# A two-layer hybrid decoder trunk on one core: injection weights in 192 columns, activations requested tile by tile, picked dots fetched eight slots ahead

**Profiler page.** The page is one execution under the profiler, slowest core; times in us unless marked ns, Lnnn a source line. Parts: engine busy times, 40 slices in busy tenths (PEclk is TensorE's granted clock), DMA queues, the critical chain, the costliest instruction groups (busy, mean ns, idle before and its releaser), DMA issues. The chain is left out here.

```text
span 4838.9 us, 54395 instructions
## 1 busy us (share of the span) xinstructions
PE 4470.8 (92%) x21288; PEld 3636.9 (75%) x21288; DVE 2704.9 (56%) x4831; ACT 1729.9 (36%) x2157; POOL 706.4 (15%) x564
## 2 busy tenths in 40 slices
PE   5699988899999999988988998889999999999998
PEld 4578767667888888766766876767778888887776
DVE  6544244437755532799874523353676454258887
ACT  3344222333335542332323522323333455233333
POOL 0010010000000000454530201000000000035564
PEclk9899998999999999999999999899999999999999
DMA  4422223221446654887982222322234566479997
GB/s 172 157 92 88 87 80 132 96 78 64 144 144 190 211 189 166 316 301 283 338 318 109 105 87 89 97 76 81 92 119 144 166 208 203 158 279 350 339 348 271
DMA packets 349247, 842.86 MB, mean 174 GB/s; under 512 B 31296, under 2 KB 191808, under 8 KB 333632
## 3 DMA queue, kind: packets, MB, share of 16 engines
q1 hardware_dynamic: 303936, 705.00, 41.8%
q0 software_dynamic: 45056, 134.38, 7.4%
HBM read 683.56 MB, written 151.52 MB: 173 GB/s over the span
## 5 line engine op out<-in xcount | busy, mean ns | idle before, releaser
L2171 DVE TENSOR_TENSOR ul<-u,uh 128x1024 fp32r<-128x1024 f32 x256 | 313.4, 1224 | 735.1 <-ACT uh L2099 734.3
L2028 POOL DMA_INDIRECT pick_d<-gelu_of_dots,pick x256 | 278.0, 1086 | 3001.8 <-DMA gelu_of_dots<-ge 2581.9
L2073 PE MATMUL psum<-vh,ah 128*128 128x512 f32 x1536 | 486.9, 399 | 85.1 <-DVE al L2302 85.0
L310 DVE TENSOR_TENSOR w_lo<-w,w_hi 128x1024 fp32r<-128x1024 f32 x168 | 226.8, 1353 | 603.7 <-ACT w_hi L305 602.5
L2041 PE MATMUL psum<-h_lo,uh 128*128 128x512 f32 x2048 | 516.3, 394 | 11.9 <-DVE ul L2171 11.9
L2041 PE MATMUL psum<-h_hi,ul 128*128 128x512 f32 x2048 | 508.2, 390 | 0.0
L2041 PE MATMUL psum<-h_hi,uh 128*128 128x512 f32 x2048 | 505.8, 389 | 0.0
L2073 PE MATMUL psum<-vl,ah 128*128 128x512 f32 x1536 | 479.8, 394 | 0.0
L2073 PE MATMUL psum<-vh,al 128*128 128x512 f32 x1536 | 479.5, 394 | 0.0
L2130 ACT CAST vh<-v 128x1024 fp32r<-128x1024 f32 x256 | 268.7, 1050 | 532.5 <-PE psum L2073 466.4
L2041 PEld LDWEIGHTS psum<-h_lo,uh 128*128 128x128 f32 x2048 | 381.9, 189 | 90.6 <-DVE ul L2171 13.5
(11 more groups left out here) (442 smaller groups left out, 6641.8 us busy)
## 6 DMA issues: line engine op xcount, KB each, us to landing
u<-in_peer_u SPq DMA_DIRECT2D x256, 512.0 KB, 3.7
v<-in_peer_v SPq DMA_DIRECT2D x256, 512.0 KB, 6.2
gelu_of_dots<-ge SPq DMA_DIRECT2D x256, 256.0 KB, 2.2
gates_by_group<-held SPq DMA_DIRECT2D x24, 2048.0 KB, 9.8
act<-gelu_of_dots SPq DMA_DIRECT2D x64, 768.0 KB, 7.4
gate<-gates_by_group SPq DMA_DIRECT2D x64, 768.0 KB, 9.6
w<-in_w_fm SPq DMA_DIRECT2D x12, 2048.0 KB, 8.2
w<-in_w_gate SPq DMA_DIRECT2D x12, 2048.0 KB, 8.0
```

The costliest lines, as they stand in the source:

```text
L310: v.tensor_tensor(self.shaped(self.lo[q % 2], t), self.unit_of(t, p, q), self.shaped(self.hi[q % 2], t).bitcast(F32), ALU.subtract).then_i ...
L2028: pool.indirect_dma_start(pick_d[:, c:c + 1], None, every_dot, bass.IndirectOffsetOnAxis(ap=pick[:, 1, c:c + 1], axis=0)).then_inc(m.rows_ ...
L2073: mm = nc.tensor.matmul(sum_bank(b, half), q[p][:, b * P:(b + 1) * P], w[p][:, half * W:(half + 1) * W], start=(n == 0 and x == 0), stop=( ...
L2171: v.tensor_tensor(fw(ul[r]), u[r][:], fw(uh[r]).bitcast(F32), ALU.subtract).then_inc(s["u_lo"], 1)
```

**Timings so far.**

| what | value |
|---|---|
| median of 3 runs | 4836.53 us (4829.16 to 4846.28) |
| the profiled execution: its own time, its span | 4840.8 us, 4838.9 us |
| busy share of the span: TensorE, VectorE, ScalarE, GpSimd | 92%, 56%, 36%, 15% |
| mean granted TensorE clock | 0.965 |
| TensorE busy, 2100 to 2300 us (second half of the expert stage, first layer) | 171.74 of 200 us; VectorE 187.30 |
| TensorE busy, 4400 to 4600 us (the same, second layer) | 191.65 of 200 us; VectorE 165.96 |
| VectorE waits for picked rows, both layers | 69.1 us in 47 waits |
| `v` 512 KB, `act` 768 KB, `gate` 768 KB: median from issue to landing | 6.2, 7.4, 9.6 us |

**Reference program.**

```python
def s5(...):            # 32 groups, 16 channels and 64 complex states each
    bu_re = jnp.einsum('blgc,gpc->blgp', uf, bb_re)      # injection
    bu_im = jnp.einsum('blgc,gpc->blgp', uf, bb_im)
    _, _, x_re, x_im = lax.associative_scan(combine, (ar_full, ai_full, bu_re, bu_im), axis=1)
    ...
def peer(h, wq, keys, u_tab, v_tab):    # 8 heads, the best 16 of 128*128 experts for each
    ...                                 # idx and gates from two top-k steps and a softmax
    u = u_tab[ii]
    act = jax.nn.gelu(jnp.einsum('bthkd,btd->bthk', u, hh).astype(F32)) * gg
    vv = v_tab[ii]
    return jnp.einsum('bthk,bthkd->btd', act.astype(h.dtype), vv)
```

**Change tried.** The table is turned once per group, into 128 columns; two copies lay it into `wmat` as 192 columns (the 128, and the first 64 again), so that columns 0 to 127 are the straight weights and 64 to 191 the swapped ones. In the expert stage the GELUs come in one 192 KB request per tile, four tiles ahead, instead of 768 KB for four tiles. The picked dots are fetched eight slots ahead of the rows, with semaphores of their own, and are weighted in one instruction per eight slots.

```diff
-        wmat = [sb(f"wmat{i}", [P, 2, 2, P]) for i in range(2)]
+        wmat = [sb(f"wmat{i}", [P, 2, 3 * S5P]) for i in range(2)]
...
-                            nc.tensor.transpose(psum[:, 6 + b, 2 * y * P:(2 * y + 1) * P], wz, m.ident[:])
-                            mm = nc.tensor.matmul(psum[:, 6 + b, (2 * y + 1) * P:(2 * y + 2) * P], wz, m.perm[:], start=True, stop=True)
+                            mm = nc.tensor.transpose(psum[:, 6 + b, y * P:(y + 1) * P], wz, m.ident[:])
...
-                            nc.tensor.matmul(psum[:, (g // 4) % 2, cols], w[:, g % 2, 0, :], uc[:, g, :], start=True, stop=True)
-                            nc.tensor.matmul(psum[:, 2 + (g // 4) % 2, cols], w[:, g % 2, 1, :], uc[:, g, :], start=True, stop=True).then_inc(s["inj_mm"], 1)
+                            nc.tensor.matmul(psum[:, (g // 4) % 2, cols], w[:, g % 2, 0:P], uc[:, g, :], start=True, stop=True)
+                            nc.tensor.matmul(psum[:, 2 + (g // 4) % 2, cols], w[:, g % 2, S5P:], uc[:, g, :], start=True, stop=True).then_inc(s["inj_mm"], 1)
...
-                    a.copy(wmat[c % 2][:].rearrange("p g a k -> p (g a k)"), psum[:, 6 + c % 2, :]).then_inc(s["w_copied"], 1)
+                    turned = psum[:, 6 + c % 2, 0:2 * P].rearrange("p (y k) -> p y k", y=2)
+                    a.copy(wmat[c % 2][:, :, 0:P], turned).then_inc(s["w_copied"], 1)
+                    a.copy(wmat[c % 2][:, :, P:], turned[:, :, 0:S5P]).then_inc(s["w_copied"], 1)
...
+                def load_act(n):
+                    if n >= 2 * GE:
+                        sp.wait_ge(s["act_lo"], n - 2 * GE + 1)
+                    sp.dma_start(act[n // GE % 2][:, n % GE, :], tile_at(dots_dram, n)[:, T0:]).then_inc(d_in[n % (2 * GE)], 16)
+
                 def load_v(n):
                     g = n // GE
                     if n % GE == 0:
                         if g >= 2:
-                            sp.wait_ge(s["act_lo"], (g - 1) * GE)
-                        sp.dma_start(act[g % 2][:], dots_dram[g * GE:(g + 1) * GE].rearrange("n p t -> p n t")[:, :, T0:]).then_inc(d_in[g % 2], 16)
+                            sp.wait_ge(s["gated"], (g - 1) * GE)
...
                     sp.dma_start(vv[n % VR][:], tile_at(io["peer_v"], row0 + n)).then_inc(v_in[n % VR], 16)
+                    if n + AHEAD < PK:
+                        load_act(n + AHEAD)
...
+                        for k in range(AHEAD):
+                            load_act(k)
                         for k in range(VR):
                             load_v(k)
...
+                def fetch_dots(c):
+                    g = c // DG
+                    if g >= 2 and c % DG == 0:
+                        pool.wait_ge(s["weighed_few"], g - 1)
+                    pool.indirect_dma_start(pick_d[:, c:c + 1], None, every_dot, bass.IndirectOffsetOnAxis(ap=pick[:, 1, c:c + 1], axis=0)).then_inc(m.dots_picked[g % 2], 16)
+
+                for c in range(DG):
+                    fetch_dots(c)
                 for c in range(SLOTS):
                     if c >= NG:
                         pool.wait_ge(s["joined"], c - NG + 1)
-                    pool.indirect_dma_start(pick_d[:, c:c + 1], None, every_dot, bass.IndirectOffsetOnAxis(ap=pick[:, 1, c:c + 1], axis=0)).then_inc(m.rows_picked[c % NG], 16)
+                    if c + DG < SLOTS:
+                        fetch_dots(c + DG)
                     pool.indirect_dma_start(rows[c % NG][:], None, every_v, bass.IndirectOffsetOnAxis(ap=pick[:, 0, c:c + 1], axis=0)).then_inc(m.rows_picked[c % NG], 16)
...
                 def join(c):
+                    if c % DG == 0:
+                        g = c // DG
+                        v.wait_ge(m.dots_picked[g % 2], dots_here(g))
+                        d = pick_d[:, c:c + DG]
+                        v.tensor_tensor(d, d, pick_w[:, c:c + DG], ALU.mult).then_inc(s["weighed_few"], 1)
+                        v.wait_ge(s["weighed_few"], g + 1)
                     v.wait_ge(m.rows_picked[c % NG], rows_here(c))
-                    d = pick_d[:, c:c + 1]
-                    v.tensor_tensor(d, d, pick_w[:, c:c + 1], ALU.mult).then_inc(s["weighed_few"], 1)
-                    v.wait_ge(s["weighed_few"], c + 1)
...
-                        v.wait_ge(d_in[g % 2], 16 * (g // 2 + 1))
+                    v.wait_ge(d_in[n % (2 * GE)], 16 * (n // (2 * GE) + 1))
```

More of the change, by code:

```diff
@@ L1002, in _ @@
                         else:
-                            pe.wait_ge(s["w_copied"], c - 1)
+                            pe.wait_ge(s["w_copied"], 2 * (c - 1))
                         for y in range(2):
                             wz = tabs.gb[:, 2 * c + y, :, :].rearrange("p j c -> p (j c)")
-                            nc.tensor.transpose(psum[:, 6 + b, 2 * y * P:(2 * y + 1) * P], wz, m.ident[:])
-                            mm = nc.tensor.matmul(psum[:, 6 + b, (2 * y + 1) * P:(2 * y + 2) * P], wz, m.perm[:], start=True, stop=True)
+                            mm = nc.tensor.transpose(psum[:, 6 + b, y * P:(y + 1) * P], wz, m.ident[:])
                         mm.then_inc(s["w_mm"], 1)
                     if c:
-                        pe.wait_ge(s["w_copied"], c)
+                        pe.wait_ge(s["w_copied"], 2 * c)
                         for g in (2 * c - 2, 2 * c - 1):
@@ L1020, in toeplitz_blocks @@
                     if c < 2:
-                        pe.wait_ge(s["w_copied"], G5 // 2)
+                        pe.wait_ge(s["w_copied"], G5)
                     else:
@@ L1881, in experts_stage @@
     NBT, NH, NB = N // BT, N // HT, N // P
-    NG, VR = 3, 3
+    NG, VR, AHEAD, DG = 3, 3, 4, 8
     JOIN0 = 6
@@ L1889, in experts_stage @@
                                    "listed", "turned", "list_copied", "gate_lo", "ids_made", "hot_i", "hot_j", "weighed", "gate_mm", "gate_copied",
-                                   "gate_out0", "gate_out1", "v_in0", "v_in1", "v_in2", "g_in0", "g_in1", "d_in0", "d_in1", "v_hi", "v_lo", "gated",
+                                   "gate_out0", "gate_out1", "v_in0", "v_in1", "v_in2", "g_in0", "g_in1", *(f"d_in{i}" for i in range(2 * GE)), "v_hi", "v_lo", "gated",
                                    "act_hi", "act_lo", "y_mm", "block_done", "x_added",
@@ L1947, in experts_stage @@
         u_here = lambda n: 16 * (l * len(range(n % RING, PK, RING)) + n // RING + 1)
-        v_in, g_in, d_in = [s[f"v_in{i}"] for i in range(VR)], pair("g_in"), pair("d_in")
+        v_in, g_in, d_in = [s[f"v_in{i}"] for i in range(VR)], pair("g_in"), [s[f"d_in{i}"] for i in range(2 * GE)]
         row0 = l * PK
@@ L1952, in experts_stage @@
         every_dot = dots_dram.rearrange("n p (t a) -> (n p t) a", a=1)
-        rows_here = lambda c: 32 * (l * len(range(c % NG, SLOTS, NG)) + c // NG + 1)
+        rows_here = lambda c: 16 * (l * len(range(c % NG, SLOTS, NG)) + c // NG + 1)
+        dots_here = lambda g: 16 * DG * (l * len(range(g % 2, SLOTS // DG, 2)) + g // 2 + 1)
         joins = {}
@@ L2645, in trunk @@
     m.rows_picked = [nc.alloc_semaphore(f"rows_picked{i}") for i in range(3)]
+    m.dots_picked = [nc.alloc_semaphore(f"dots_picked{i}") for i in range(2)]
     m.memory_in = nc.alloc_semaphore("memory_in")
```

**After the run.** The edit saved 1.1% of the run time.

The changed kernel took 4778.95 us (median of 4 runs, 4770.64 to 4807.04), against 4835.77 us before (4 runs). The ratio is 0.9891, with a 95% interval of 0.9846 to 0.9935: about 53 us less, outside the range that was given. The profiled execution took 4770.64 us with a span of 4768.8 us, 70 us less than the one of before.

A forecast was written before the change was run, and what follows sets the result against it. TensorE was taken to pace the injection and limit the expert stage's second half, starving where VectorE is full. Terms 14 (injection) + 10 (weightings) + 2 (GELU requests) = 26 us off 4836.5 gave about 4811 us, range 4793 to 4829.

The forecast's parts named there:

- The injection, 14 us: Injection, TensorE-paced: dropping two permuting matmuls a step gains 0.44 us times 16 steps times 2 layers, 14 us.
- the two smaller copies hide: Injection, ScalarE: two copies of 384 columns in place of 512, estimated 0.7 us together, still hide in the 1.07 us step.
- VectorE's small weightings, 10 us: Expert stage, second half: 22 us of VectorE time saved per layer; TensorE gets back 8 us in the first, 2 in the second.
- The first row: Expert stage: eight dots issued first delay the first row by about 10 us, covered by the first join's late start.
- The GELU requests, 1 to 3 us: Expert stage, second half: requests in quarters leave the v tile less to queue behind every fourth tile, gaining 1 to 3 us.
- the row fetches gain nothing: Expert stage: picked-row fetches gain nothing, as GpSimd still issues one dot ahead of each row.
- The rival that the forecast named: Expert stage: rows and v tiles land later, VectorE's 69 us of row waits double, half reaching TensorE: about 4855 us; slower: 0.06.

**Why the prediction was wrong.**

The forecast was 26 us less, with 8 to 44 us less as the range; 53 us were measured. The main cause is the requests for the GELUs: they were priced at 1 to 3 us, and in smaller pieces alone they made the kernel 28 us faster.

Each of the three parts of the change was also built alone. These runs stood beside 25 more runs of the kernel before, with a median of 4832.38 us, and their ratios are to those.

**The injection, 14 us: right.** The reasoning was that two permuting matmuls of 0.22 us leave each of 32 steps and that the two smaller copies hide. Each layer's injection went from 24.7 to 17.9 us, 13.6 us in all, and with the injection weights changed alone the kernel took 4821.76 us, 13 us less. The copies measured 0.37 and 0.27 us, 0.64 against an estimate of 0.7.

**VectorE's small weightings, 10 us: right in kind.** The forecast let 8 us come back to TensorE in the first layer, where table work fills VectorE, and 2 in the second. With the picked dots fetched ahead and weighted eight at a time alone, the second half of the expert stage took 606.3 us in the first layer, where three kernels that leave that stage alone took 614.5 to 618.6, and 550.6 us in the second, where these took 547.0 to 551.4. The whole kernel was 15 us faster (interval 7 to 23). The first row was requested 10 to 11 us later, as the forecast had it, and the first join stayed within 2 us of its place or came earlier.

**The GELU requests, 1 to 3 us: the step that failed.** The forecast said that requests in quarters leave the `v` tile "less to queue behind" and priced that as next to nothing. With the requests made tile by tile alone the kernel took 4804.00 us, 28 us less (interval 18 to 37), more than either other part; by the granted clocks of the runs some 8 of these are clock, an estimate. The second half of the expert stage was 14.5 us shorter in the first layer and 11.0 in the second.

Not only the size was off; the wait was the wrong one. Before, 768 KB of activations and 768 KB of gates were requested half a microsecond apart, once in four tiles. What stood behind them came late: `v` tiles, for which ScalarE waited 24.3 us in the second layer, seven of eight times at tiles whose number four divides, and also the picked rows, which GpSimd requests on another queue. One such request took 10.6 us where the median is 7.8. The forecast held that the row fetches gain nothing, because GpSimd still issues one dot ahead of each row; it looked at GpSimd's issuing, and not at what the rows wait for once they are requested. In the second layer 17.1 of TensorE's 19.0 us of waits come right behind a wait of VectorE for picked rows and 1.8 us behind a late `v` tile. With the requests tile by tile 9.7 us were left, all of them behind picked rows; VectorE's longest wait for rows went from 3.9 to 2.6 us. In the first layer TensorE's waits within 6 us after one for picked rows went from 19.7 to 11.2 us, and those after a late `v` tile from 12.9 to 12.0. This path is read from the traces, wait by wait; that it is the cause is argued from them, as no run changes the rows' lateness alone.

That the requests are the cause, a second run bears out: with the large request kept whole and put behind the `v` tile the second half took 605.8 and 537.6 us, against 604.1 and 536.0 with the small ones. So the size is not needed for the gain. In the runs this gave only 11 us (interval 5 to 17), and as it also pulls the two large requests apart, it does not tell whether the place or the distance did it.

**What the forecast left out on the other side.** The requests for the first activations stand ahead of the last tiles of the dense dots. That stage took 751 in place of 748 us in each layer with the whole change, and 753 with the tile-by-tile requests alone, where TensorE waited once for a late `u` tile, 3.7 and 4.0 us. With the large request put behind the `v` tile the stage took 747.5 and 748.6, nothing more. The rival that the forecast named, picked rows landing later, did not come: VectorE's waits for them were 35.3 and 33.7 us in the two layers before and 21.9 and 31.9 after. (Its terms make 4857 us, where it says about 4855.)

**The clock, much of it not the change's.** The two profiled executions differ by 70 us, and 21 of these lie in 64 short matmuls a layer that the diff does not touch: 24.6 and 25.0 us at a granted clock of 0.56 and 0.55 before, 14.3 and 14.2 us at 1.00 after. With the injection changed alone that stretch was slow in one layer and fast in the other; with only the GELU requests changed, fast and slow. With nine matmuls whose result nobody reads put into the 1.96 us in which TensorE stood still just before it, it was fast in both layers, and the kernel before became 12 us faster though it did more. The Trainium skill, "TensorE: Matmul & The Clock Gate", section "HAM oscillation — how this bites in real kernels", tells of a TensorE that falls back to the lower clock through its waits for a DMA. Here a wait of 1.96 us for ScalarE went before the fall, and with it filled there was none: 14.1 to 14.2 us in all four stretches, two of the kernel before and two of the changed one. Compared with both kernels filled the change gives about 39 us (25 to 53), and by the profiled executions without that stretch 48. So most of the 53 us are the change's own. How much of the rest is chance in this clock, the interval of 31 to 74 us does not tell. At 39 us the forecast would have come out inside its range with the same step wrong.

The three parts changed alone give 0.9972 x 0.9969 x 0.9943 = 0.9884, the whole change 0.9891: they add up, within their intervals, the clock of each included.

**What to carry to other kernels.**

When large requests for later use are issued close together, ask what is requested just behind them, in other queues too, and list the waits by tile number: waits that recur with the period of the large requests name them. Then start at the engine that limits and go back from each of its waits: the engine that released it may itself have just waited for a DMA, and that one counts, not the longest wait of some other engine. Splitting the large request, or pulling it apart from its neighbour with the urgent one between, both shortened the stretch here. Before comparing two profiles, compare the granted clock of every stretch that the change does not touch, and leave the difference there out of the change's account. Compare a run only with the runs of before that stood beside it.

**What was not expected of the hardware.**

A TensorE that was busy for 24.79 of 24.80 us had the lower clock, 1.2 GHz, for most of that stretch (0.56 granted on the mean). The same matmuls in the same order took 14.2 us or 25 us, in seven of twelve unfilled stretches the longer, without any change to them. The idle time just before was 1.75 to 2.17 us ahead of the slow ones and 1.42 to 2.24 us ahead of the fast ones. The half pace is not tied to one place: the injection of the second layer, 17.9 us in its new form as a rule, took 31.7 us once, at 0.50 to 0.58. And picked rows that GpSimd requested on its own queue, right behind 1.5 MB on the queue of SyncE, took 10.6 us in place of the median 7.8.
